# A two-layer decoder trunk in split fp32: every on-chip buffer at a multiple of 64 bytes instead of 32

### What does this kernel compute?

```python
D_MODEL, D_FF, N_EXPERTS, TOP_K, DEPTH = 1024, 2816, 8, 2, 2
for l in range(DEPTH):
    mod = c_act @ w_ada[l] + b_ada[l]                # 6 x 1024 values per sequence
    sh1, sc1, gt1, sh2, sc2, gt2 = split(mod, 6)
    h = x * (1.0 + sc1) + sh1
    y, s_new, vn = token_mixer(h, ...)               # h @ w_in, gMLP and HGRN2 heads, @ w_out
    x = layer_norm(ALPHA * x + gt1 * y, ...)
    h = x * (1.0 + sc2) + sh2
    f_out = swiglu(h, ...) if l % 2 == 0 else moe_swiglu(h, ...)
    x = layer_norm(ALPHA * x + gt2 * f_out, ...)
```

### Which lines change?

The helper that makes each on-chip buffer asks for a start address that is a multiple of 64 bytes in each partition; the default is 32. Nothing else is different.

```diff
         def sb(name, shape, dt=F32, c=ctx):
-            return c.enter_context(nc.sbuf_tensor(name, shape, dt))
+            return c.enter_context(nc.sbuf_tensor(name, shape, dt, align_bytes=64))
```

### What does the profiler show before the change?

The page is one execution under the profiler, slowest core; times in us unless marked ns, Lnnn a source line. Parts: engine busy times, 40 slices in busy tenths (PEclk is TensorE's granted clock), DMA queues, the critical chain, the costliest instruction groups (busy, mean ns, idle before and its releaser), DMA issues.

```text
span 1503.4 us, 24649 instructions
## 1 busy us (share of the span) xinstructions
PE 1452.4 (97%) x9704; PEld 1264.1 (84%) x9704; DVE 1172.4 (78%) x1247; ACT 900.8 (60%) x843; POOL 74.4 (5%) x109
## 2 busy tenths in 40 slices
PE   6999999999999999989999999999999999999995
PEld 5999889999998999867888888888878888888874
DVE  2557877666577668868789889898898898988987
ACT  2647555333334765556677776776767767767764
POOL 3100000000000100014000000000000000000000
PEclk9999999999999999998999999999999999999998
DMA  9995387644544734465899999999999999999997
GB/s 336 362 328 161 100 306 265 212 142 139 169 145 165 231 127 151 157 230 176 321 362 360 349 374 343 365 361 343 373 342 356 372 344 365 360 345 359 346 363 273
DMA packets 220615, 423.82 MB, mean 282 GB/s; under 512 B 8159, under 2 KB 80009, under 8 KB 220502
## 3 DMA queue, kind: packets, MB, share of 16 engines
q1 hardware_dynamic: 215670, 405.46, 76.9%
q0 software_dynamic: 4832, 16.79, 3.4%
HBM read 414.09 MB, written 8.13 MB: 281 GB/s over the span
## 4 chain that ended last, share of the span: by engine, by line
PE 78%; DVE 7%; ACT 3%; issue 2%; DMA 1%; POOL 0%; DVEq 0%; ACTq 0%; POOLq 0%
PE bank L840 16%; PE bank L842 16%; PE bank L841 16%; PE bank L843 7%; PE bank L844 7%; PE bank L845 7%; PE bank L1436 1%; PE bank L1011 1%; DVE w_lo L1989 1%; PE bank L862 1%; ACT w_hi L1590 1%; DMA raw_ring<-in_e_down_dram 1%; DVE w_lo L1980 1%; PE bank L1491 1%; PE bank L1492 1%
## 5 line engine op out<-in xcount | busy, mean ns | idle before, releaser
L1989 DVE TENSOR_TENSOR w_lo<-raw_ring,w_hi 128x2048 fp32r<-128x2048 f32 x261 | 597.6, 2291 | 88.3 <-ACT w_hi L1682 87.4
L1682 ACT ACTIVATE w_hi<-raw_ring 128x2048 fp32r<-128x2048 f32 x262 | 502.8, 1919 | 229.7 <-PE bank L842 206.7
L840 PE MATMUL bank<-w_hi,xg_hi 128*128 128x512 f32 (+1 forms) x768 | 295.9, 385 | 4.9 <-DVE xg_lo L2539 3.4
L842 PE MATMUL bank<-w_hi,xg_lo 128*128 128x512 f32 (+1 forms) x768 | 290.7, 379 | 0.0
L841 PE MATMUL bank<-w_lo,xg_hi 128*128 128x512 f32 (+1 forms) x768 | 290.5, 378 | 0.0
L843 PE MATMUL bank<-act_hi,w_hi 128*128 128x320 f32 x704 | 221.7, 315 | 0.7 <-issue 0.5
L844 PE MATMUL bank<-act_lo,w_hi 128*128 128x320 f32 x704 | 217.6, 309 | 0.0
L845 PE MATMUL bank<-act_hi,w_lo 128*128 128x320 f32 x704 | 217.5, 309 | 0.0
L1980 DVE TENSOR_TENSOR w_lo<-raw_ring,w_hi 128x2048 fp32r<-128x2048 f32 x65 | 148.5, 2287 | 63.0 <-ACT w_hi L1590 62.9
L840 PEld LDWEIGHTS bank<-w_hi,xg_hi 128*128 128x128 f32 x768 | 145.5, 189 | 30.9 <-DVE xg_lo L2539 3.6
L842 PEld LDWEIGHTS bank<-w_hi,xg_lo 128*128 128x128 f32 x768 | 145.4, 189 | 29.5
(11 more groups left out here) (403 smaller groups left out, 1885.5 us busy)
## 6 DMA issues: line engine op xcount, KB each, us to landing
raw_ring<-in_e_up_dram SPq DMA_DIRECT2D x89, 1024.0 KB, 5.5
raw_ring<-in_e_gate_dram SPq DMA_DIRECT2D x88, 1024.0 KB, 5.6
raw_ring<-in_e_down_dram SPq DMA_DIRECT2D x88, 1024.0 KB, 5.5
raw_ring<-in_w_ada_dram SPq DMA_DIRECT2D x24, 1024.0 KB, 9.4
raw_ring<-in_w_in_dram SPq DMA_DIRECT2D x24, 1024.0 KB, 7.9
raw_ring<-in_w_ff_gate_dram SPq DMA_DIRECT2D x11, 1024.0 KB, 5.5
raw_ring<-in_w_ff_up_dram SPq DMA_DIRECT2D x11, 1024.0 KB, 5.4
raw_ring<-in_w_ff_down_dram SPq DMA_DIRECT2D x11, 1024.0 KB, 4.8
```

Of the source, the lines that this page charges most:

```text
L840: pe.matmul(out, xh, wh, start=start, stop=False)
L842: return pe.matmul(out, xl, wh, start=False, stop=stop)
L1682: act.activation(w_hi[:, (NSPLIT + i) % SPL, :], moe_raw(i % NR), ACT.Copy).then_inc(hi_ready.sem, 1)
L1989: dve.tensor_tensor(w_lo[:, r, :], moe_raw(i % NR), w_hi[:, r, :].bitcast(F32), ALU.subtract).then_inc(lo_ready.sem, 1)
```

### How long did it take before?

| | us |
|---|---|
| median of 3 runs | 1505.6 (1505.44 to 1507.34) |
| the profiled execution's own time | 1505.16 |
| its span | 1503.4 |
| PE busy, matmul | 1452.4 (97%) |
| PEld busy, weight load | 1264.1 (84%) |
| DVE busy | 1172.4 (78%) |
| ACT busy | 900.8 (60%) |
| POOL busy | 74.4 (5%) |
| moved by DMA | 423.82 MB, mean 282 GB/s |

### Faster or slower?

The kernel now needs 0.9% less time.

The changed kernel takes 1492.28 us (median of 4 runs, 1491.59 to 1493.88) against 1505.84 us before (4 runs, 1505.44 to 1507.34). The ratio is 0.991, 95% interval 0.9892 to 0.9927. The profiled execution took 1491.64 us, its span is 1489.9 us against 1503.4. Both kernels have 24,649 instructions, in the same order on every engine, and move the same 423.82 MB. TensorE is without a matmul for 51.0 us of the span before and 51.1 after. So the difference of 13.5 us lies in how long the same matmuls take.

A forecast was written before the change was run, and what follows sets the result against it. The prediction took PE (TensorE) to bound the kernel nearly everywhere. It summed 0 from PE and 0 to -2.4 us from mostly hidden transfers to 1505.3 us, with a range of 1500.5 to 1510.

The forecast's parts named there:

- the term put at 0 for TensorE's matmuls: All TensorE matmuls: moving operand's address sets their duration, so moved start addresses change their time by 0 us.
- TensorE bounds the expert stage: From 700 to 1400 us: PE busy 699.10 of 700 us, so only matmul durations or others falling behind move the time.
- The weights and raw_ring stay: On-chip buffers: raw_ring, w_hi, w_lo keep their addresses; those after eps, fold and warm move 32 bytes or a little more.
- The moving operand of the expert stage stays: Expert stage: w_hi or w_lo stays, at 397 ns for 512 columns and 280 for 256.
- The mixer shows that a moving buffer off the multiple of 64 costs nothing: Mixer: act_hi or act_lo moving, off the multiple, 320 columns take 309 ns, as the line through expert figures gives.
- The transfers save 0 to 2.4 us: Six loads into ff_spare: at most 0.4 us each, 2.4 us in all, mostly hidden.
- Strongest way to the slower side: Expert stage: both operands' reads collide, 1% on matmuls, plus 7 us, 1512.6 us; chance of over 0.2% slower 0.12.

### Why was the prediction wrong?

The prediction said 1505.3 us, no change, with a range of 1500.5 to 1510; measured were 1492.28 us, ratio 0.991. The main cause: in the expert stage the change happened to bring the buffers of the stationary operand (xg_hi, xg_lo, aT_hi, aT_lo) to the same remainder modulo 256 bytes as those of the moving operand (w_hi, w_lo). A 512-column matmul then follows the one ahead after 227 ns instead of 234 (medians), and the busy time of the six costliest groups of the expert stage falls from 1295.9 to 1279.2 us. Moving the stationary buffers alone, by 160 bytes, so that the remainders are equal, took 1493.02 us against 1506.59, ratio 0.991. With stationary buffers and weights all 160 bytes past a multiple of 256, so that the remainders are equal but none is on a multiple of 64, it was 1495.85 us, ratio 0.9932. With every buffer except the stationary ones on a multiple of 64 it was 1506.53 us against 1507.19, ratio 0.9991. Below, distance is the start of the stationary buffer minus that of the moving one, modulo 256 bytes: 96 in the kernel before, 0 in the changed one.

The step that failed is the term put at 0 for TensorE's matmuls, on the ground that a matmul costs what the address of its moving operand makes it cost, and that this operand stays. TensorE's busy time fell by 13.6 us with the moving operand where it was, because the stationary one moved relative to it.

Point by point:

- *TensorE bounds the expert stage, so the time moves only if matmuls change or others fall behind.* Right. They changed, and the span fell by 13.5 us with PE's 13.6 us.
- *The weights and raw_ring stay, the others move by 32 bytes or a little more.* Right about which buffers move and about the remainders modulo 64: the allocator put raw_ring at 16512 and w_hi at 49280 in both kernels. The amounts were not worked out. They were 160 bytes for most and 416 for the second xg pair, and they counted: they took the distance from 96 to 0.
- *The moving operand of the expert stage stays, hence the 397 ns of a 512-column matmul stay.* This is the step that failed. The row of a matmul names two operands, and the stationary one moved; its load overlaps with the matmul ahead. The fall from 397 to 391 ns with xg_hi and from 396 to 389 with aT_hi is the whole result.
- *The mixer shows that a moving buffer off the multiple of 64 costs nothing, as its 320-column matmuls take the 309 ns that the expert rows for 256 and 512 columns give by a straight line.* This was the evidence for the failed step, and it could not carry it. All three rows had been taken with the two operands 96 bytes apart, only with the roles swapped in the mixer (act_hi and act_lo at 224 past a multiple of 256, the weights at 128), so no case with equal remainders was in the comparison. Besides, 320 columns is where the test is blind. After the change the line through 283 and 391 ns gives 283 + 64 x 108 / 256 = 310 ns at 320 columns. The lines before and after cross near there, and the mixer reads 309 ns in both kernels. An agreement at one point could not tell them apart.
- *The transfers save 0 to 2.4 us.* The loads of the modulation weights land in 9.3 us after 9.4 in raw_ring and in 9.7 after 9.8 in ff_spare, and TensorE's time without a matmul did not change (51.0 and 51.1 us); no gain from there shows.
- *Strongest way to the slower side: operands on the same half of a 64-byte line collide, plus 7 us.* The right pair of operands, with the wrong sign and the wrong modulus. The half of 64 bytes does not decide: with both operands 32 past a multiple of 64 and 128 bytes apart the kernel took 1504.19 us, ratio 0.9977. At 512 columns the spacing is shortest with equal starts modulo 256 and longer at the three other distances measured. The size would have been fair: 1.3% on those groups (16.7 of 1295.9 us). As a case for a faster kernel it was not weighed at all.

The range was too narrow for the same reason. A change that moves an operand of instructions that fill 97% of the span gets its uncertainty from them: 1% on the six groups is 13 us, and the range reached down by 4.8.

The Trainium skill, on the page TensorE: Matmul & The Clock Gate, in the section Step-by-step: what each phase is for, says that TensorE reads the moving operand and the weights through two independent ports and that "Loading the next tile's weights doesn't steal SBUF read bandwidth from the running matmul." By that sentence the place of the weights relative to the moving operand would not matter. The runs here differ: the same pair of streams has a median spacing of 234 or 227 ns by the distance of the two buffers alone. The measurement decides; that bandwidth is what is lost is not shown. The Trainium skill's page SBUF — State Buffer, section Operand start alignment, lets an operand start at any multiple of its element size and says that this is about what is legal and not about speed. This case agrees: every layout ran, and the times of the eight layouts differed by up to 0.9%.

What is shown is that the distance modulo 256 decides, over 0, 32, 96 and 128 bytes with eight layouts; distance 0 was tried with both operands at 128 and both at 160. Modulo 128 would not do: with only the stationary buffers moved onto multiples of 64, the distance is 128, which is 0 by that modulus, and the kernel took 1503.23 us, ratio 0.9974. A larger modulus is not needed: in the changed kernel the first pair of xg buffers is 256 bytes off modulo 512 and the second 0, and the spacings of the products that read them are alike (means of 228.0 and 228.5 ns in the two stretches of the first, 228.4 in both of the second). What is only argued is the place: that the read of the next stationary operand and that of the moving one meet in the memory. No run took the weight loads away. Distances 64, 160, 192 and 224 were not tried for the 512-column products.

### What carries over to other kernels?

When many 512-column matmuls in rounded fp32 each load a new stationary operand, give the stationary and the moving buffers the same start modulo 256 bytes; a few bytes of padding gave 0.9% here. Asking for multiples of 64 does not ensure it: the stationary buffers on multiples of 64, with 128 bytes between the remainders, gave 0.26%. For 256-column matmuls it gave no gain: they followed each other 2 to 3 ns later here with equal remainders. And before using one row to show that a factor has no effect, check that the row would show the effect, and that the rows it is compared with are free of it.

### What did the runs show of the hardware?

- The median spacing of matmuls that each load a new stationary operand, at a granted clock of 1.00, is 120, 147 and 227 ns for 256, 320 and 512 columns when both operands start at the same remainder modulo 256 bytes (distance 0), on a line of 0.417 to 0.42 ns a column and 13 ns besides. With starts 96 bytes apart it is 117 to 118, 147 and 234 ns: shorter at 256 columns, the same at 320, longer at 512. That the disturbed case is the faster one at 256 was not expected, and is not explained.
- The aT products of 512 columns take 389 to 390 ns at distance 0, 395 at 128, 395 to 396 at 32 and 396 to 397 at 96: one clear step between equal starts and all others, and small ones among these.
- With distance 0 many of the first ten 512-column matmuls after an interruption still come at 231 to 236 ns; from the eleventh on nearly all come at 226 or 227. So the addresses are not all that sets the spacing; what else does is not shown.
- With a faster TensorE the wait for the loads grows. ScalarE's waits for TensorE to free a slot fell from 185.8 us to 164.4 in 700 to 1400 us; its waits for loads into raw_ring there, which were 7.7, 5.5 and 1.4 us before, became:

```profile
ACT w_hi L1682 <- PE bank L842: 164.4, 203, 4.5
...
ACT w_hi L1682 <- DMA raw_ring<-in_e_gate_dram: 12.8, 15, 2.2
ACT w_hi L1682 <- DMA raw_ring<-in_e_up_dram: 9.8, 8, 2.1
ACT w_hi L1682 <- DMA raw_ring<-in_e_down_dram: 3.3, 4, 1.2
```

  That is 25.9 us in all against 14.6, with the DMA engines at 1.00 after 0.99. TensorE is still busy for 698.63 of the 700 us, so these waits cost next to nothing yet.
